# Output products of four layers: the first block of weights goes behind the first quarter of the transposed rows

**Profile.** The page is one execution under the profiler, slowest core; times in us unless marked ns, Lnnn a source line. Parts: engine busy times, 40 slices in busy tenths (PEclk is TensorE's granted clock), DMA queues, the critical chain, the costliest instruction groups (busy, mean ns, idle before and its releaser), DMA issues. The chain is left out here.

```text
span 4449.1 us, 51901 instructions
## 1 busy us (share of the span) xinstructions
PE 3658.4 (82%) x20190; PEld 3188.3 (72%) x20190; DVE 2712.3 (61%) x3565; ACT 1971.1 (44%) x2950; POOL 664.0 (15%) x493
## 2 busy tenths in 40 slices
PE   7998687575999693999839998796777899968787
PEld 6787566465999593898629997584666898856666
DVE  6454498437888527887358887533564205658834
ACT  4222111414777402887227776343653222237722
POOL 2343000001111002000120110220212332210012
PEclk8999798797999796999869999898998999988888
DMA  4333412445999411100358998311022522245360
GB/s 143 104 109 109 149 71 76 154 169 197 396 397 397 156 65 58 35 12 15 133 202 340 395 397 288 135 67 36 16 85 99 149 90 85 86 142 167 122 208 38
DMA packets 318875, 677.53 MB, mean 152 GB/s; under 512 B 58343, under 2 KB 215271, under 8 KB 301224
## 3 DMA queue, kind: packets, MB, share of 16 engines
q1 hardware_dynamic: 289304, 565.41, 35.3%
q0 software_dynamic: 29328, 108.81, 7.3%
HBM read 551.59 MB, written 122.55 MB: 152 GB/s over the span
## 5 line engine op out<-in xcount | busy, mean ns | idle before, releaser
L1764 DVE TENSOR_TENSOR w_lo<-w_raw,w_hi 128x1536 fp32r<-128x1536 f32 (+1 forms) x344 | 646.2, 1905 | 103.6 <-ACT w_hi L1758 99.3
L1758 ACT ACTIVATE w_hi<-w_raw 128x1536 fp32r<-128x1536 f32 (+1 forms) x352 | 563.9, 1607 | 180.1 <-PE ps L188 175.2
L186 PE MATMUL ps<-uT_hi,w_hi 128*128 128x512 f32 (+1 forms) x1008 | 402.7, 400 | 25.3 <-DVE w_lo L445 15.3
L187 PE MATMUL ps<-uT_lo,w_hi 128*128 128x512 f32 (+1 forms) x1008 | 395.6, 392 | 0.0
L188 PE MATMUL ps<-uT_hi,w_lo 128*128 128x512 f32 (+1 forms) x1008 | 395.3, 392 | 0.0
L186 PE MATMUL ps<-w_hi,xT_hi 128*128 128x384 f32 x1024 | 347.7, 340 | 5.9 <-DVE xT_lo L1896 5.9
L188 PE MATMUL ps<-w_hi,xT_lo 128*128 128x384 f32 x1024 | 344.8, 337 | 0.0
L187 PE MATMUL ps<-w_lo,xT_hi 128*128 128x384 f32 x1024 | 344.4, 336 | 0.0
L186 PE MATMUL ps<-w_hi,y_hi 128*128 128x512 f32 x640 | 253.2, 396 | 77.1 <-DVE w_lo L385 77.1
L186 PE MATMUL ps<-w_hi,uT_hi 128*128 128x256 f32 x960 | 268.6, 280 | 0.0
L188 PE MATMUL ps<-w_hi,uT_lo 128*128 128x256 f32 x960 | 268.4, 280 | 0.0
(11 more groups left out here) (485 smaller groups left out, 8935.6 us busy)
## 6 DMA issues: line engine op xcount, KB each, us to landing
w_raw<-in_exp_w_gate SPq DMA_DIRECT2D x128, 768.0 KB, 10.7
w_raw<-in_exp_w_up SPq DMA_DIRECT2D x128, 768.0 KB, 8.4
w_raw<-in_exp_w_down SPq DMA_DIRECT2D x96, 1024.0 KB, 8.1
w_raw<-in_ssd_w_in SPq DMA_DIRECT2D x21, 1024.0 KB, 6.1
rows<-csD SPq DMA_DIRECT2D x8, 2048.0 KB, 11.0
KD<-kst POOLq DMA_DIRECT2D x12, 1024.0 KB, 4.2
K<-KD SPq DMA_DIRECT2D x12, 1024.0 KB, 4.8
y_raw<-yD SPq DMA_DIRECT2D x24, 512.0 KB, 8.3
```

What stands on the lines that cost most here:

```text
L186: e.matmul(out, a.hi, b.hi, start=start, stop=False)
L187: e.matmul(out, a.hi, b.lo, start=False, stop=False)
L1758: e.activation(wsp[n % NSPLIT].hi[:, 0:w], raw[n % NRAW][:, 0:w], ACT.Copy).then_inc(*w_hi.inc())
L1764: e.tensor_tensor(o.lo[:, 0:w], raw[n % NRAW][:, 0:w], o.hi[:, 0:w].bitcast(F32), ALU.subtract).then_inc(*done.inc())
```

**Old kernel.**

| | before |
|---|---|
| time, median of three runs | 4454.89 us |
| profiled execution: time / span | 4450.94 us / 4449.1 us |
| TensorE matmuls busy | 3658.4 us (82%) |
| VectorE busy | 2712.3 us (61%) |
| ScalarE busy | 1971.1 us (44%) |
| GpSimd busy | 664.0 us (15%) |
| first start of a cast of rows `y_hi`, last | 855.1 us, 4341.5 us |
| `w_hi` x `y_hi` matmuls of the output products | 640, 253.2 us |

**Task.**

```python
h = h + jnp.concatenate([main, cross], axis=-1) @ w_out[i]      # layers 0 and 1: 1024 x 1024 by 1024 x 1024
...
return jnp.einsum('bse,ed->bsd', y, w_out)                      # layers 2 and 3: K is 1024 and 2048
x = _layernorm(DN_ALPHA * x + y, ln_g, ln_b)
```

**Patch.** SyncE issues part 0 of the first rows, then the first block of weights, then the parts 1, 2 and 3, and then the other two blocks. ScalarE and VectorE take their casts in the same order: part 0, the block of weights, the other parts. GpSimd and TensorE are unchanged, and so is everything from the second block on.

```diff
--- before.py
+++ after.py
@@ -1575,8 +1575,8 @@
         self.y_in = P.dsems("y_in", 4)
         self.y_hi, self.y_lo_v, self.y_lo_g = P.sem("y_hi"), P.sem("y_lo_v"), P.sem("y_lo_g")
 
-    def load_y(self, e, q):
-        for c in range(4):
+    def load_y(self, e, q, cs=range(4)):
+        for c in cs:
             if q:
                 e.wait_ge(*(self.y_lo_g if c % 2 else self.y_lo_v).at(2 * q - 1 + c // 2))
             e.dma_start(self.raw[c][:], self.yv[:, q * 4:q * 4 + 4, c * 256:c * 256 + 256]).then_inc(*self.y_in[c].dma())
@@ -1584,8 +1584,8 @@
     def y_part(self, q, c):
         return self.y[q % 2][:, :, c * 256:c * 256 + 256]
 
-    def split_hi(self, e, q):
-        for c in range(4):
+    def split_hi(self, e, q, cs=range(4)):
+        for c in cs:
             e.wait_ge(*self.y_in[c].landed(q + 1))
             if q >= 2 and c == 0:
                 e.wait_ge(*self.mm.at(16 * (q - 1)))
@@ -1598,9 +1598,11 @@
             e.tensor_tensor(o.lo, self.raw[c][:], o.hi.bitcast(F32), ALU.subtract).then_inc(*done.inc())
 
     def sync(self, e, load_res):
-        self.load_y(e, 0)
         W = self.W
-        for b in range(W.nraw):
+        self.load_y(e, 0, (0,))
+        W.load(e, 0)
+        self.load_y(e, 0, (1, 2, 3))
+        for b in range(1, W.nraw):
             if b < self.NB:
                 W.load(e, b)
         load_res(e)
@@ -1627,8 +1629,9 @@
                 m.then_inc(*self.mm.inc())
 
     def vector(self, e, on_tile=None):
-        self.split_lo(e, 0, (0, 2), self.y_lo_v)
+        self.split_lo(e, 0, (0,), self.y_lo_v)
         self.W.lo(e, 0)
+        self.split_lo(e, 0, (2,), self.y_lo_v)
         for b in range(self.NB):
             ch = b % 2
             self.W.lo(e, b + 1)
@@ -1647,8 +1650,9 @@
                 self.split_lo(e, b // 2 + 1, (0, 2), self.y_lo_v)
 
     def scalar(self, e, load_res=None):
-        self.split_hi(e, 0)
+        self.split_hi(e, 0, (0,))
         self.W.hi(e, 0)
+        self.split_hi(e, 0, (1, 2, 3))
         if load_res is not None:
             load_res(e)
         for b in range(self.NB):
```

**Outcome.** The kernel needs nearly the same time, 0.49% less.

| | before | after |
|---|---|---|
| time, median of five runs each | 4454.89 us | 4428.08 us |
| lowest to highest | 4449.83 to 4459.01 us | 4426.73 to 4433.78 us |
| ratio after / before | | 0.9951 (95% interval 0.9936 to 0.9966) |
| profiled execution: time / span | 4450.94 / 4449.1 us | 4431.36 / 4429.6 us |
| TensorE matmuls busy | 3658.4 us | 3660.8 us |

The account below looks back on a forecast made before the run. The prediction took the kernel, where the change acts, to be bound by TensorE; four starts gaining 3.6 to 4.4 us each gave 4454.9 - 16.5 = 4438.4 us, range 4433 to 4447 us.

Parts of the forecast that it names:

- TensorE bound, four starts: Output products' four phases: matmuls run without a gap once begun (30.00 us busy of 30.00), so each phase's end moves up equally.
- The late parts do no harm: Postponed row quarters: the second is needed only at the third tile, after 24 matmuls; its transfer and casts end long before.
- The term per start: Start of each output-product phase: weights sent ahead of three quarters land 4.41 us earlier, moving both casts and first matmul up.
- Up to 0.8 us per start for two engines casting at once: VectorE's weight cast at each start, now beside GpSimd's cast of the second quarter: a cost of up to 0.8 us.
- The total: Four starts: 3.6 to 4.4 us gained each, 14 to 18 us together; 4454.9 - 16.5 = 4438.4 us.
- The way to a slower kernel, a lower clock in the expert phases: Expert phases: shifted against their transfers, TensorE gets a lower clock, costing over 16 us, ending near 4465 us; slower: chance 0.04.

**Why the prediction was right in direction and too small in size.**

**The main cause.** Four output products begin with a wait of TensorE for the first block of weights, whose chain is a transfer, a cast on ScalarE (1.91 us) and a subtraction on VectorE (2.29 us). With three of four parts of the rows put behind the weights, the wait before the first matmuls fell from 77.1 to 57.6 us over the four starts, and the span of the profiled execution by 19.5 us too; that the two agree so closely is in part luck, as other stretches, from 5.9 us shorter to 6.3 us longer, nearly cancel. With the new order of transfers but the old order of casts the wait was 82.9 us and the time 1.0005 of before; with the new order of casts but the old one of transfers 79.3 us and 0.9998; with two parts ahead of the weights instead of one 66.6 us and 0.998. So it takes both orders, and the position of the weights in the queue sets the size. By the semaphore records of the five traces, the first transfers of every start land in the order of issue: in the first phase after the change the first part at 848.72 us, the weights at 851.71 us and the other parts at 853.21, 854.78 and 856.27 us. The Trainium skill, "DMA: Bandwidth & Descriptors", section "Queues, rings and completion order", states that on each DMA engine descriptors are consumed in the order of its ring; the traces here agree, with the weights' cast in the first phase 2.93, 5.16 and 7.26 us after that of the first part, for one, two and four parts ahead.

**TensorE bound, four starts: right.** The prediction said that these phases run without gaps once begun and so move up as a whole. From the first transfer to the last addition they became 20.6 us shorter, against 19.5 us at their starts (the difference is taken up at the end).

**The late parts do no harm: right.** The prediction held that the second part would be ready long before the third tile of rows. In the first phase the second part's low half was done at 858.20 us, its first matmul came at 863.39 us, and TensorE was busy in 88.00 of 88 us from 857 to 945 us.

**The term per start: too small.** The prediction took 4.41 us per start, the distance from the landing of the first part to that of the fourth, from the first of the four phases, and used it for all. That phase had the shortest distance. The last phase before the change shows another, in its timeline:

```profile
4235.03 1.06 ACT L1592 ACTIVATE y_hi<-y_raw 128x1024 fp32r<-128x1024 f32 x1 [14.89 <-DMA y_raw<-y2D]
...
4240.11 1.06 ACT L1592 ACTIVATE y_hi<-y_raw 128x1024 fp32r<-128x1024 f32 x1 [0.44 <-DMA y_raw<-y2D]
...
4242.81 1.91 ACT L379 ACTIVATE w_hi<-w_raw 128x2048 fp32r<-128x2048 f32 x1 [1.64 <-DMA w_raw<-in_ssd_w_out]
4244.75 2.29 DVE L385 TENSOR_TENSOR w_lo<-w_raw,w_hi 128x2048 fp32r<-128x2048 f32 x1 [3.69 <-ACT w_hi L379]
...
4247.14 0.77 PE L186 MATMUL ps<-w_hi,y_hi 128*128 128x512 f32 x1 [21.84 <-DVE w_lo L385]
```

From the first part's cast to the fourth's it is 4240.11 - 4235.03 = 5.08 us; in the second and third phase it is 5.46 and 5.39 us (2138.16 - 2132.70 and 3326.32 - 3320.93). The four distances add up to 20.3 us, not to 4 x 4.41 = 17.6 us. In the kernel with the new casts and the old order of transfers, the landings of the first and the fourth part lay 5.6 to 5.9 us apart at all four starts, so the one start that the prediction read was the shortest of eight. Why the distance differs from start to start, no run shows. Nor is the distance quite the gain. The weights were cast 2.85, 2.71, 2.71 and 2.70 us after the part ahead of them before, and 2.93, 3.13, 3.55 and 2.68 us after, 1.3 us more in all, while the first part itself was cast 0.5 us sooner after the first transfer, again in all: 20.3 - 1.3 + 0.5 = 19.5 us. The starts gained 4.74, 4.96, 4.64 and 5.16 us.

**Up to 0.8 us per start for two engines casting at once: wrong.** The prediction charged VectorE's cast of the weights for running beside GpSimd's cast of the second part. GpSimd did begin inside it, but VectorE's cast kept its 2.29 us at all four starts; GpSimd's took 3.46 us instead in the first. The row that the charge was read from is a VectorE cast of rows which began at 859.11 us and took 2.06 us; GpSimd had begun ahead of it and ran to 860.09 us:

```profile
857.75 2.34 POOL L1598 TENSOR_TENSOR y_lo<-y_raw,y_hi 128x1024 fp32r<-128x1024 f32 x1 [79.50 <-ACT y_hi L1592]
```

It is the one that comes second that is held up, and after the change that is never the cast of the first block of weights. (The second block's can be: in the first phase it took 2.73 us, while TensorE was at work on the first block.) Where GpSimd came first, in the kernel with the new transfers and the old casts, VectorE's cast of the first block did take 3.10 us in the last phase.

**The total.** The sum of 16.5 us was 3.0 us short of the 19.5 us that the starts gained: 2.7 us from the distance (20.3 against 17.6 us) and 1.1 us from the charge (17.6 - 16.5), less the 0.8 us by which the gain stayed under the distances. The measured median, 4428.1 us, lies below the range of 4433 to 4447 us; by the ratio, 0.9951 x 4454.89 = 4433.1 us, the time is at its lower end. The median is 26.8 us under the one before, and the ratio says 21.8 us with 15.1 to 28.5 us as its interval. The 19.5 us of the starts lie inside that interval, so it is not shown that there is a rest to explain: the stretches outside the four phases differ by -5.9 to +6.3 us between the two profiled executions and cancel to 1.1 us, and single runs of the kernel before lie 9 us apart. The range had allowed little for that.

**The way to a slower kernel, a lower clock in the expert phases: did not come.** While the experts' weights are cast, TensorE was granted the full clock (1.00) before and after, in both expert phases (1059 to 1474 and 2340 to 2756 us before, 1049 to 1464 and 2323 to 2739 us after), and over the whole profiled execution 0.909 before and 0.911 after.

**What to carry to other kernels.**

At the start of a stage, fetch and convert first what the first instruction of the bottleneck engine needs, in the order of its need; an operand used only microseconds later stands behind it. The order has to be changed in the transfers and in the programs of the engines that convert alike: either alone gained nothing here (ratios 1.0005 and 0.9998, against 0.9951 for both). Where a start occurs several times, read the distance from each of them, not from the first.

**What the runs showed of the hardware.**

VectorE and GpSimd, casting at once, took turns rather than sharing. The timeline after the change, first phase, around the first matmul:

```profile
853.68 2.29 DVE L385 TENSOR_TENSOR w_lo<-w_raw,w_hi 128x2048 fp32r<-128x2048 f32 x1 [2.49 <-ACT w_hi L379]
854.74 3.46 POOL L1598 TENSOR_TENSOR y_lo<-y_raw,y_hi 128x1024 fp32r<-128x1024 f32 x1 [82.53 <-ACT y_hi L1592]
...
855.89 3.39 DVE L1598 TENSOR_TENSOR y_lo<-y_raw,y_hi 128x1024 fp32r<-128x1024 f32 x1
```

GpSimd's subtraction, 2.34 us where it was not held up, begins 855.97 - 854.74 = 1.23 us before VectorE's ends; 1.23 + 2.34 = 3.57 us, near its 3.46 us. VectorE's next subtraction, 1.23 us by itself, is listed from 855.89 us and ends at 859.28 us, 1.08 us after GpSimd's end at 858.20 us. The Trainium skill, "SBUF — State Buffer", section "Who interferes with whom", states that a VectorE instruction with two inputs in SBUF contends with a GpSimd instruction that reads SBUF, and that the order of issue decides which of the two is blocked. By that rule the first cast keeps its time and the second ends later by the overlap; these three rows agree. The wait lies inside the record of the cast that is held up, so it counts as busy: VectorE's busy time grew from 2712.3 to 2730.4 us with no work added, and its 20 subtractions of rows in the four phases alone from 27.8 to 47.7 us.

TensorE began every one of the four phases at the lower of its two clock levels (1.2 GHz) after its wait, and how long it stayed there differed. The busy time by stretch after the change, with the granted clock third from the end:

```profile
856.10:859.90 3.80, 3.80 (x9) 3.06 (x10) 3.18 (x1) 1.95 (x2) 3.80 (x2) 0.51 1.05 388
3312.40:3317.50 5.10, 5.10 (x12) 4.08 (x13) 3.17 (x1) 1.06 (x1) 5.10 (x2) 0.51 1.05 393
3317.60:3325.00 7.40, 7.40 (x34) 6.13 (x33) 0.00 (x0) 4.34 (x5) 0.19 (x1) 1.00 1.03 407
```

From the first matmul to the first fast one it was 6.1 us (872.80 - 866.71) before and 3.9 us (859.96 - 856.07) after in the first phase, 3.9 us (3337.28 - 3333.37) and 5.2 us (3317.54 - 3312.36) in the third. In the first phase after the change a matmul begins every 0.43 us at the lower level and every 0.23 us at the higher one (2.4 GHz, granted clock 1.00), so by estimate a little under half of a longer stay is lost: 2.2 us less gained about 1.0 us in the first phase, and 1.3 us more cost about 0.6 us in the third. That is most of the difference between what the starts gained there (4.74 and 4.64 us) and what the whole phases did (5.80 and 4.07 us).
